# Perceptrons' first products from seven block products a pair of weight units

### What is the reference?

```python
D_MODEL, SEQ, D_FF = 1024, 512, 4 * D_MODEL

def squared_relu_mlp(h, w1, w2):
    a = jax.nn.relu(h @ w1)
    return (a * a) @ w2

def second_block(x, ...):
    for layer in range(2):
        h = rmsnorm_2(x, norm_gains[layer, 0])
        x = x + (stick_breaking_mixer(h, ...) if layer == 0 else hgrn2_mixer(h, ...))
        h = rmsnorm_2(x, norm_gains[layer, 1])
        x = x + squared_relu_mlp(h, mlp_w1[layer], mlp_w2[layer])
    return x
```

### What was edited?

The first four `up` units of a layer stay as they are. Each other two neighbouring units (v, v+1), with the features' halves and the tokens' halves, are taken as two by two blocks. With a and b the two halves of v's weights, c and d those of v+1, and x11, x21 the feature halves of the left 256 tokens, x12, x22 those of the right, seven products of 4 x 128 features by 256 tokens (12 matmuls of 256 columns each) stand for eight: the sums of weights (a-c, c+d, c+d-a, b-c-d+a) are made by VectorE per pair and those of activations once a layer; three weight sums are split in high and low by ScalarE and GpSimd, beside the units. TensorE adds four of the seven up in one bank and two in another, ScalarE copies the bank's state three times a pair (`kept`), and VectorE combines banks and copies in the eviction. The order of one group on TensorE is M1 M2 M6 M7 M5 of the first pair, M1 of the second, M3 M4 of the first, M2 M6 M7 M5 of the second; its M3 and M4 come inside the following `down`. The buffers of the curve and of the square go from four to two each.

Lines taken away are those of `mlp` above and not shown; waits that only number semaphores are left out.

```diff
...
+        relu = [sb(f"hidden_relu{i}_", [P, T]) for i in range(2)]
+        squ = [S.sin, S.kpe_sq]
+        factor = S.cos
+        wsum = sb("block_weight_", [P, 3, 4 * P])
+        whi = sb("block_weight_hi_", [P, 3, 4 * P], F32R)
+        wlo = sb("block_weight_lo_", [P, 3, 4 * P], F32R)
+        kept = sb("block_kept_", [P, 3, HALF])
+        low_f, low = S.pair(lambda name, shape, dt: scope.enter_context(nc.sbuf_tensor(name, shape, dt)), f"block_low{layer}", 6)
+
...
+        runs = [("up", 0, u0)]
+        for i in range(3):
+            b = u0 + 4 + 16 * i
+            runs += [("up", 2 * i + 1, b), ("down", 2 * i, b + 4), ("up", 2 * i + 2, b + 8), ("down", 2 * i + 1, b + 12)]
+        runs += [("up", 7, u0 + 52), ("down", 6, u0 + 56), ("down", 7, u0 + 60)]
...
+        def pair_of(c, j):
+            return q0 + 2 * (c - 1) + j
+        pairs = {}
+        for kind, c, b in runs:
+            if kind == "up" and c:
+                pairs[b], pairs[b + 2] = pair_of(c, 0), pair_of(c, 1)
...
         def gpsimd(pool):
+            for u in range(u0 + RING - LAG, min(u0 + 64 + RING - LAG, W.n)):
+                W.low_units(pool, u, u + 1)
+                if u - 1 in pairs:
+                    q = pairs[u - 1]
+                    for s in range(3):
+                        pool.wait_ge(w_high, 3 * q + s + 1)
+                        for a in range(0, 4 * P, PIECE):
+                            part = slice(a, a + PIECE)
+                            done = pool.tensor_tensor(wlo[:, s, part], wsum[:, s, part], whi[:, s, part].bitcast(F32),
+                                                      ALU.subtract)
+                        done.then_inc(w_low, 1)
...
+            def block(n, weights, acts, begins):
+                to, i = S.ps[n][:, 0:HALF], 0
+                for (wh, wl), (ah, al) in zip(weights, acts):
+                    for l, r in ((wl, ah), (wh, al), (wh, ah)):
+                        last = pe.matmul(to, l, r, start=begins and i == 0, stop=i == 11, skip_group_check=True)
+                        i += 1
+                return last
+
+            def unit(v, a):
+                return [W.tile(v, a + k) for k in range(4)]
+
+            def extra(s):
+                return [(whi[:, s, k * P:(k + 1) * P], wlo[:, s, k * P:(k + 1) * P]) for k in range(4)]
+
...
+            def x_sum(n):
+                if n == 3:
+                    return x_part(0, right)
+                return [(thi[:, 4 * n + k, :], low[:, 4 * n + k, :]) for k in range(4)]
+
+            def bank(q):
+                return 0 if (q - q0) % 2 == 0 else 3
...
+            def m1(q):
+                v = unit_of[q]
+                pe.wait_ge(W.split_done, v + 1)
+                if q < q0 + 2:
+                    pe.wait_ge(evicted, whole_done(bank(q)))
+                else:
+                    pe.wait_ge(evicted, ev(q - 2, 5))
+                block(bank(q), unit(v, 0), x_part(0, left), True).then_inc(chained, 1)
+
+            def m2(q):
+                if q == q0:
+                    pe.wait_ge(evicted, whole_done(1))
+                else:
+                    pe.wait_ge(evicted, ev(q - 1, 2))
+                block(1, unit(unit_of[q], 4), x_part(4, left), True).then_inc(W.used, 1)
+
+            def m6(q):
+                pe.wait_ge(kept_done, kd(q, 1))
+                pe.wait_ge(w_low, 3 * q + 1)
+                x_ready(q, 1)
+                block(bank(q), extra(0), x_sum(1), False).then_inc(w_used, 1)
+
+            def m7(q):
+                if q == q0:
+                    pe.wait_ge(evicted, whole_done(2))
+                else:
+                    pe.wait_ge(evicted, ev(q - 1, 7))
+                pe.wait_ge(w_low, 3 * q + 2)
+                x_ready(q, 2)
+                block(2, extra(1), x_sum(2), True).then_inc(w_used, 1)
+
+            def m5(q):
+                pe.wait_ge(kept_done, kd(q, 2))
+                pe.wait_ge(W.split_done, unit_of[q] + 2)
+                x_ready(q, 3)
+                block(bank(q), unit(unit_of[q] + 1, 0), x_sum(0), False).then_inc(chained, 1)
+
+            def m3(q):
+                pe.wait_ge(kept_done, kd(q, 3))
+                pe.wait_ge(w_low, 3 * q + 3)
+                block(bank(q), extra(2), x_part(4, right), False).then_inc(w_used, 1)
+
+            def m4(q):
+                pe.wait_ge(evicted, ev(q, 3))
+                x_ready(q, 4)
+                block(2, unit(unit_of[q] + 1, 4), x_sum(3), False).then_inc(W.used, 1)
+
+            def up(c):
+                a, b = pair_of(c, 0), pair_of(c, 1)
+                m1(a)
+                m2(a)
+                m6(a)
+                m7(a)
+                m5(a)
+                m1(b)
+                m3(a)
+                m4(a)
+                m2(b)
+                m6(b)
+                m7(b)
+                m5(b)
+
+            def down(c, b, behind):
+                pe.wait_ge(lo_done, tiles0 + 4 * c + 4)
...
+                    pe.wait_ge(W.split_done, b + r + 1)
+                    wait(pe, added, sums0 + 8 * c + 2 * r - 2)
                     for m in range(2):
                         last = products(pe, S.ps[4 + r % 2 * 2 + m][:, :],
+                                        ((W.tile(b + r, k, m * P, P, 256), (hhi[c % 2][:, k, :], hlo[c % 2][:, k, :]))
                                          for k in range(4)))
+                        if behind is not None and r == 0 and m == 0:
+                            m3(behind)
+                            m4(behind)
                     last.then_inc(W.used, 1)
+            behind = None
...
+            def squares(c, r):
+                n = tiles0 + 4 * c + r
+                wait(act, lo_done, n - 1)
+                act.activation(hhi[c % 2][:, r, :], relu[r % 2][:, :], ACT.Square).then_inc(squared, 1)
+                act.activation(squ[r % 2][:, :], relu[r % 2][:, :], ACT.Square).then_inc(squared, 1)
+
+            def keep(q, n):
+                act.wait_ge((chained, w_used, chained)[n], (2 * q + 1, 3 * q + 1, 2 * q + 2)[n])
+                if q:
+                    act.wait_ge(evicted, ev(q - 1, (1, 6, 3)[n]))
+                act.activation(kept[:, n, :], S.ps[0 if (q - q0) % 2 == 0 else 3][:, 0:HALF], ACT.Copy).then_inc(kept_done, 1)
...
+            def high_sum(q, s):
+                act.wait_ge(w_sums, 4 * q + (3, 1, 4)[s])
+                if s == 1:
+                    act.wait_ge(w_sums, 4 * q + 3)
+                wait(act, w_used, 3 * (q - 1) + s + 1)
+                act.activation(whi[:, s, :], wsum[:, s, :], ACT.Copy).then_inc(w_high, 1)
...
+            for kind, c, b in runs:
+                if kind == "up" and c == 0:
+                    for k in range(4):
+                        scale(k)
+                    for k in range(4):
+                        scale_right(k)
+                    used(b)
+                    norm.rooted(act)
+                    high_x(0)
+                    used(b + 1)
+                    high_x(1)
+                    high_x(2)
+                    for s in range(3):
+                        high_sum(q0, s)
+                    for r in range(4):
+                        act.wait_ge(evicted, whole_done(r))
+                        squares(0, r)
+                        if r >= 2:
+                            used(b + r)
+                    high_x(3)
+                elif kind == "up":
+                    a, n = pair_of(c, 0), pair_of(c, 1)
+                    keep(a, 0)
+                    keep(a, 1)
+                    used(b)
+                    high_sum(n, 0)
+                    keep(a, 2)
+                    high_sum(n, 1)
+                    keep(n, 0)
+                    act.wait_ge(evicted, ev(a, 5))
+                    squares(c, 0)
+                    high_sum(n, 2)
+                    used(b + 1)
+                    act.wait_ge(evicted, ev(a, 7))
+                    squares(c, 1)
+                    keep(n, 1)
+                    used(b + 2)
+                    keep(n, 2)
+                    act.wait_ge(evicted, ev(n, 5))
+                    squares(c, 2)
+                    used(b + 3)
+                    act.wait_ge(evicted, ev(n, 7))
+                    squares(c, 3)
+                else:
+                    for r in range(4):
+                        used(b + r)
+                        if r == 1 and b + 4 in pairs:
+                            for s in range(3):
+                                high_sum(pairs[b + 4], s)
+                        if later is not None and c == 7:
+                            for t in (2 * r, 2 * r + 1):
+                                later.act_tile(act, t)
...
+            def sum_x(n, k):
+                if n == 0:
+                    dve.wait_ge(kept_done, scaled0 + k + 1)
+                    out, src, g, other = low_f[:, k, :], S.x[:, k, right], gains(k), low_f[:, k, :]
+                elif n == 1:
+                    dve.wait_ge(evicted, summed0 + k + 1)
```

(258 more changed lines are left out.)

27 lines of the change are left out of this document (4 added, 23 removed).

### What does the profiler show before the change?

One profiled execution on the slowest core, in us unless ns is written; L12 is line 12 of the kernel. 1 busy time (PEld: TensorE's weight loads), 2 busy tenths in 40 slices (PEclk: granted clock), 3 DMA queues, 4 the chain that ended last, 5 costly groups with the idle time before them and its releaser, 6 DMA issues.

```text
span 1971.5 us, 25895 instructions
## 1 busy us (share of the span) xinstructions
PE 1943.0 (99%) x9872; PEld 1584.8 (80%) x9872; DVE 904.2 (46%) x1701; ACT 696.1 (35%) x1134; POOL 902.0 (46%) x1165
## 2 busy tenths in 40 slices
PE   7999999999999999999999999999999999999998
PEld 5888777888888877778888888788888888888886
DVE  5548765621114466665323333474655463333331
ACT  4455445532233455564222222332222242222221
POOL 4327333455556433315654555543333166455552
PEclk9999999999999999999999999999999999999999
DMA  6214122133333211213333333322221133333331
GB/s 173 67 33 128 46 62 54 49 96 96 94 105 104 79 52 47 64 33 86 107 96 96 94 94 97 100 75 65 60 59 55 42 87 116 96 89 95 96 96 53
DMA packets 269149, 159.68 MB, mean 81 GB/s; under 512 B 6137, under 2 KB 267489, under 8 KB 269026
## 3 DMA queue, kind: packets, MB, share of 16 engines
q1 hardware_dynamic: 269026, 158.02, 27.7%
HBM read 155.91 MB, written 2.10 MB: 80 GB/s over the span
## 4 chain that ended last, share of the span: by engine, by line
PE 94%; DVE 2%; ACT 1%; POOL 1%; issue 1%; DMA 0%; ACTq 0%; DVEq 0%; SPq 0%
PE bank L251 35%; PE bank L612 7%; PE bank L614 7%; PE bank L613 6%; PE bank L2276 3%; PE bank L2311 3%; PE bank L2278 3%; PE bank L2277 3%; PE bank L1589 3%; PE bank L414 2%; PE bank L1591 2%; PE bank L1590 2%; PE bank L416 2%; PE bank L415 2%; PE bank L787 1%; POOL weight_lo L233 1%
## 5 line engine op out<-in xcount | busy, mean ns | idle before, releaser
L233 POOL TENSOR_TENSOR weight_lo<-weight_stage,weight_hi 128x256 fp32r<-128x256 f32 x1160 | 901.6, 811 | 1039.7 <-ACT weight_hi L221 1039.7
L221 ACT ACTIVATE weight_hi<-weight_stage 128x1024 fp32r<-128x1024 f32 (+2 forms) x303 | 308.5, 1020 | 321.2 <-PE bank L251 243.7
L251 PE MATMUL bank<-hidden_hi,weight_hi 128*128 128x512 f32 x512 | 201.7, 394 | 0.0
L251 PE MATMUL bank<-hidden_hi,weight_lo 128*128 128x512 f32 x512 | 201.7, 394 | 0.0
L251 PE MATMUL bank<-hidden_lo,weight_hi 128*128 128x512 f32 x512 | 201.7, 394 | 0.0
L612 PE MATMUL bank<-a_hi,weight_lo 128*128 128x512 f32 (+1 forms) x464 | 198.0, 427 | 1.7 <-POOL weight_lo L233 1.3
L251 PE MATMUL bank<-a_hi,weight_lo 128*128 128x512 f32 x512 | 199.7, 390 | 0.0
L251 PE MATMUL bank<-a_lo_rounded,weight_hi 128*128 128x512 f32 x512 | 199.3, 389 | 0.0
L251 PE MATMUL bank<-a_hi,weight_hi 128*128 128x512 f32 x512 | 199.2, 389 | 0.0
L1984 DVE TENSOR_TENSOR x_t<-x_t,bank 128x512 f32<-128x512 f32 x128 | 82.5, 683 | 250.2 <-PE bank L251 250.2
L613 PE MATMUL bank<-a_lo_rounded,weight_hi 128*128 128x512 f32 (+1 forms) x464 | 182.5, 393 | 0.0
(11 more groups left out here) (338 smaller groups left out, 3468.4 us busy)
## 6 DMA issues: line engine op xcount, KB each, us to landing
weight_stage<-in_mlp_w SPq DMA_DIRECT2D x128, 512.0 KB, 3.9
weight_stage<-in_w_in SPq DMA_DIRECT2D x57, 512.0 KB, 3.9
weight_stage<-in_hg_w_in SPq DMA_DIRECT2D x32, 512.0 KB, 4.0
weight_stage<-in_sb_w_qkv SPq DMA_DIRECT2D x24, 512.0 KB, 3.7
weight_stage<-in_w_mkv SPq DMA_DIRECT2D x8, 512.0 KB, 3.6
weight_stage<-in_w_out SPq DMA_DIRECT2D x8, 512.0 KB, 3.6
weight_stage<-in_sb_w_o SPq DMA_DIRECT2D x8, 512.0 KB, 3.5
weight_stage<-in_hg_w_o SPq DMA_DIRECT2D x8, 512.0 KB, 3.5
```

Source lines behind the costliest of these rows:

```text
L221: act.activation(self.hi[slot][:, 0:size], self.stage[slot][:, 0:size], ACT.Copy).then_inc(self.hi_done, 1)
L233: last = pool.tensor_tensor(self.lo[slot][:, part], self.stage[slot][:, part], self.hi[slot][:, part].bitcast(F32), ALU.subtract)
L251: last = pe.matmul(out, l, r, start=n == 0, stop=n == 3 * len(pairs) - 1)
```

### How long did it take before?

| | |
|---|---|
| median of 3 runs | 1970.48 us |
| lowest, highest | 1969.57, 1973.49 us |
| the profiled execution's own time | 1973.24 us |
| its span | 1971.5 us |
| TensorE busy | 1943.0 us (99%), 9872 matmuls |
| VectorE, ScalarE, GpSimd busy | 904.2, 696.1, 902.0 us |
| HBM, mean over the span | 80 GB/s |

### What did the forecast say?

The prediction took TensorE to bound the kernel (94% of the chain that ended last). A gain of 28 us, less 8 us at layer starts and 7 us in groups, gave 13 us less: 1957 us, range 1942 to 1972.

### Did it help?

The kernel now needs 0.63% more time.

The changed kernel takes 1984.40 us (median of seven runs), against 1972.71 us for the kernel before on the same chips: ratio 1.0063, 95% interval 1.0045 to 1.008. It is slower by some 12 us. An eighth run of it, in a slow state with a mean granted clock of 0.75, took 2362.64 us and is left out; with it the median would be 1986.18 us.

A forecast was written before the change was run, and what follows sets the result against it.

The forecast's parts named there:

- the blocks' gain: Perceptrons' products on TensorE: a pair of units goes from 10.9 to 9.9 us, 28 us saved over 28 pairs.
- starts of two layers: Each layer's start: ScalarE's preparation makes the first kept block some 4 us late, 8 us lost in two layers.
- waits in 14 groups: Later groups: GpSimd's unit is ready after 16.5 us, wanted at 16.9; 0.5 us allowed in each, 7 us lost.
- net: Whole kernel: 28 - 8 - 7 = 13 us less; chance of faster 0.74, no change 0.11, slower 0.15.
- The rate of the blocks: TensorE's block products: a 256-column matmul starts every 0.118 us, as in the memory's products, against 0.227 us for 512.
- A rival, that contention makes them worth less: Forecast for the last experiment, both edits: the two gains don't add, time stays at 1957 us or more; no chance given.
- about 39 us of a group: Length of a group, into which VectorE's and ScalarE's other work was said to fit.
- The strongest way to the other side: VectorE and GpSimd slow each other, ScalarE's queue delays kept blocks: 28 pairs wait 1.6 us each, about 1987 us.

### Why was the prediction wrong?

The main cause is the start of each perceptron. TensorE stands for 9.7 us ahead of the third block product, in each of two layers, and then goes on at half its clock. With the blocks begun one group later, and what the first pair needs made that much later, the kernel took 1960.66 us instead of 1984.40, and 0.57% less than the kernel before.

The whole sum, by the stretches of the traces:

| term | predicted | measured |
|---|---|---|
| the blocks' gain | 28 us | 26.5 us: a group takes 42.29 us without waits, 44.18 before, times 14 |
| starts of two layers | 8 us lost | 25 us lost: from the first block product to that of the second group 54.90 us (946.85 to 1001.75) in place of 43.35, and 0.7 us in the whole units: 12.3; half a microsecond more in the second layer |
| waits in 14 groups | 7 us lost | 14.8 us lost: 43.35 us with the two waits, less 42.29, times 14 |
| net | 13 us less | 12.4 us more (the rest, about 1 us, at the layers' ends) |

- **The rate of the blocks was right.** The step was read from the memory's products, 256 columns wide, at 0.118 us a matmul. The blocks took 0.113 to 0.120 us. A rival, that contention makes them worth less, fell: with the start put off by a group and the groups' waits taken away by order, 24 pairs of blocks made the kernel 20.7 us faster than the one before (1950.59 against 1971.25 us).
- **The start was mis-sized, and this turned the sign.** The prediction put the first kept block, the product that waits for the copy of a bank, "some 4 us late: 8 us in two layers"; 25 us were lost. By the same sum, with 8 us the kernel would have come out some 5 us faster than before. The prediction counted ScalarE's own operations and left out what they wait for. The copy stood in ScalarE's queue behind a weight unit that needed the second pair's sum from VectorE. VectorE came to that sum only after the tiles of four whole units, begun 19.1 us into the layer (13.7 us in the kernel before) and made in turns with ScalarE. In the first layer that is 9.9 us of standing, 1.6 us for 16 matmuls at 0.21 us in place of 0.12, and 0.7 us in the first units: 12.2 us. The second layer had some 23 slow matmuls, and lost about half a microsecond more. The halved clock was not in the prediction at all.
- **That queue order is part of it, not all, was shown.** With the first pair's two copies moved ahead in ScalarE's queue, and nothing else, the kernel took 1975.43 us, 9.0 us less. The wait of 9.7 us became two of 2.6 and 2.7 us in the first layer and three of 0.8, 3.0 and 1.6 us in the second, for GpSimd's split and for copies. How the rest of the start's loss divides between GpSimd, VectorE and the clock was not tested.
- **The wait in the groups was foreseen, its size halved.** The prediction found GpSimd without slack ahead of the second products and allowed 0.5 us a group; the gap there was 0.5 us over the usual. It took VectorE's work to fit because there is room for it in the sum over a group, and so missed a second gap of 0.4 to 0.5 us: four weight sums in a row ahead of the additions that free the banks. (Its "about 39 us of a group" is short too: its own steps give two pairs at 9.9 us and 96 matmuls at 0.227 us, 41.6 us.) With GpSimd's split of the needed unit put ahead of the third weight sum's, and VectorE's four sums put behind the first two additions, a group fell from 43.35 to 42.29 us and the kernel took 1972.7 us. The two orders were changed together; that each gap belongs to the one named is read from the traces.
- **The strongest way to the other side came near the time by luck.** It named 1987 us, by waits of 1.6 us in every pair. Two of its parts are in the traces: ScalarE's ordered queue held back a kept block, and VectorE's sums took some 1.1 us beside GpSimd in place of 0.69. But the waits lay mostly in two places, once a layer.

### What carries over to other kernels?

When a change needs work prepared by other engines, cost its *first* use separately: follow the first result through every in-order queue, with what each earlier entry of the queue waits for, not only with its own duration. Slack summed over a period says little where an engine takes long work in one piece ahead of a short operation that frees a buffer; here two changes of order took back 1.06 us of each 43.35. And a new stage with an expensive start may be worth more if it begins later, behind work that needs no preparation: with four pairs of 28 fewer by blocks, the kernel became faster.

### What did the runs show of the hardware?

- The clock was halved also after two short waits of 2.6 and 2.7 us with a burst of twelve matmuls between them (granted clock 0.75 from 960 to 965 us, 16 matmuls of 256 columns at 0.21 us each), not only after one long one. It was not expected there.
- VectorE and GpSimd lengthened each other. VectorE's sum of two 128x512 tiles in the on-chip memory took 0.69 us with GpSimd idle, and 1.05 to 1.25 us in nearly all that ran beside it; GpSimd's pieces took 7.62 us for six at the layer's start, where four had taken 2.83 us in the kernel before. The Trainium skill, "SBUF — State Buffer", section "Who interferes with whom", says that a VectorE instruction with two inputs there contends with a GpSimd instruction that reads there; the direction agrees. GpSimd's own spans are rough.
- A matmul of 256 columns took 0.113 us between starts where sums of weights met tokens as they are, and 0.120 us with other operands of the same size. No run here shows why.
